# Where VectorE and ScalarE do the scan's steps inside a half: ahead of the eviction, or behind it

### Which function is being tuned?

```python
proj = jnp.einsum('bld,dn->bln', x, w_in)
u_a, z_a, b_c, c_c, h_c, z_c, g_a, g_c = jnp.split(proj, SPLIT_POINTS, axis=-1)
y_a, hr, hi = ssm_branch(u_a, h0_re, h0_im, ...)      # scan; gelu; y * sigmoid(y @ w_glu)
y_a = (y_a * jax.nn.silu(z_a)) @ w_out_a
y_c, new_buf = conv_branch(b_c, c_c, h_c, conv_buf, conv_w)   # b * conv3(c * h)
y_c = (y_c * jax.nn.silu(z_c)) @ w_out_c
merged = jax.nn.sigmoid(g_a) * y_a + jax.nn.sigmoid(g_c) * y_c
out = merged @ w_o
y = layer_norm(DN_ALPHA * x + out)
```

### What was edited?

In the conv and z_a halves of both engines, and in the g halves of ScalarE, the call scan_steps(h) moves from the end of the loop's body to directly behind split(h + 2). VectorE's g halves have this order already. The evictions, which wait for half_done of half h, then stand behind the scan's steps. No instruction is added or taken out.

```diff
 # ScalarE
         for h in range(H_CONV, H_ZA):
             split(h + 2)
+            scan_steps(h)
             n, l = divmod(h - H_CONV, 8)
...
             if l == 7:
                 act.wait_ge(half_done, h + 1)
                 act.activation(two(gate_t[:, :]), halves_of(acc[:, 1]), ACT.Sigmoid).then_inc(z_sig, 1)
-            scan_steps(h)
 
         for h in range(H_ZA, H_G):
             split(h + 2)
+            scan_steps(h)
             if h % 2:
                 n = (h - H_ZA) // 2
                 act.wait_ge(half_done, h + 1)
...
-            scan_steps(h)
 
         for h in range(H_G, H_GLU):
             split(h + 2)
+            scan_steps(h)
             if Y_LOAD < h <= Y_LOAD + NB:
                 y_high(h - Y_LOAD - 1)
...
-            scan_steps(h)
 # VectorE
         for h in range(H_CONV, H_ZA):
             split(h + 2)
+            scan_steps(h)
             n, l = divmod(h - H_CONV, 8)
...
                 dve.tensor_tensor(ct[:, :], ct[:, :], gate_t[:, :], ALU.mult).then_inc(yc_ready, 1)
-            scan_steps(h)
 
         for h in range(H_ZA, H_G):
             split(h + 2)
+            scan_steps(h)
             if h % 2:
...
                 free(n % 2)
-            scan_steps(h)
```

### What did one profiled run look like?

One profiled execution on the slowest core, in us unless ns is written; L12 is line 12 of the kernel. 1 busy time (PEld: TensorE's weight loads), 2 busy tenths in 40 slices (PEclk: granted clock), 3 DMA queues, 4 the chain that ended last, 5 costly groups with the idle time before them and its releaser, 6 DMA issues.

```text
span 1575.3 us, 26995 instructions
## 1 busy us (share of the span) xinstructions
PE 1545.9 (98%) x11690; PEld 1539.2 (98%) x11690; DVE 830.0 (53%) x1177; ACT 444.3 (28%) x582; POOL 189.0 (12%) x348
## 2 busy tenths in 40 slices
PE   8999999999999999999999999999999999999994
PEld 8999999999999999999999999999999999999994
DVE  5977374464463553643633533223733355666887
ACT  4222222222122122222222222133411122333444
POOL 0110040230311311302204113010000000000000
PEclk9999999999999999999999999999999999999997
DMA  9352362452543543634625535344544443555573
GB/s 304 125 152 91 92 166 79 116 158 75 133 133 94 146 117 122 176 109 132 161 83 165 136 115 147 104 156 150 189 141 134 125 127 125 160 187 183 183 221 107
DMA packets 87447, 221.21 MB, mean 140 GB/s; under 512 B 19744, under 2 KB 28576, under 8 KB 87328
## 3 DMA queue, kind: packets, MB, share of 16 engines
q1 hardware_dynamic: 71456, 188.78, 38.6%
q0 software_dynamic: 15872, 30.70, 8.6%
HBM read 186.55 MB, written 28.16 MB: 136 GB/s over the span
## 4 chain that ended last, share of the span: by engine, by line
PE 94%; DVE 3%; SPq 1%; DMA 1%; issue 1%; ACT 0%; DVEq 0%
PE acc L634 91%; SPq L420 1%; DMA w_raw<-in_w 1%; PE s_ps L656 1%; DVE r_all L1495 0%; PE s_ps L680 0%; PE s_ps L682 0%; DVE w_lo L979 0%; DVE r_all L1494 0%; PE s_ps L657 0%; PE s_ps L681 0%; PE s_ps L679 0%; PE k_ps L666 0%; DVE rstd L1488 0%; DVE r_all L1460 0%
## 5 line engine op out<-in xcount | busy, mean ns | idle before, releaser
L634 PE MATMUL acc<-xh,w_hi 128*128 128x288 f32 x2560 | 550.9, 297 | 3.9 <-DVE xl L987 3.7
L634 PE MATMUL acc<-xh,w_lo 128*128 128x288 f32 x2560 | 549.5, 296 | 0.0
L634 PE MATMUL acc<-xl,w_hi 128*128 128x288 f32 x2560 | 549.2, 296 | 0.0
L979 DVE TENSOR_TENSOR w_lo<-w_raw,w_hi 128x1024 fp32r<-128x1024 f32 x263 | 321.8, 1224 | 406.8 <-ACT w_hi L764 405.1
L764 ACT ACTIVATE w_hi<-w_raw 128x1024 fp32r<-128x1024 f32 x263 | 278.0, 1058 | 597.3 <-PE acc L634 578.2
L634 PEld LDWEIGHTS acc<-xh,w_hi 128*128 128x128 f32 x2560 | 412.9, 189 | 6.4 <-DVE w_lo L997 2.3
L634 PEld LDWEIGHTS acc<-xh,w_lo 128*128 128x128 f32 x2560 | 413.4, 188 | 0.0
L634 PEld LDWEIGHTS acc<-xl,w_hi 128*128 128x128 f32 x2560 | 413.4, 188 | 0.0
L634 PE MATMUL acc<-mh,w_hi 128*128 128x288 f32 x512 | 152.2, 297 | 1.0 <-DVEq L983 0.7
L634 PE MATMUL acc<-ml,w_hi 128*128 128x288 f32 x512 | 151.3, 296 | 0.0
L634 PE MATMUL acc<-mh,w_lo 128*128 128x288 f32 x512 | 151.3, 296 | 0.0
(11 more groups left out here) (275 smaller groups left out, 1467.1 us busy)
## 6 DMA issues: line engine op xcount, KB each, us to landing
w_raw<-in_w SPq DMA_DIRECT2D x263, 512.0 KB, 3.8
sg_dram<-out_st SPq DMA_DIRECT2D x32, 288.0 KB, 4.6
v_sw<-v_st POOLq DMA_DIRECT2D x32, 144.0 KB, 3.9
gc_in<-sg_dram SPq DMA_DIRECT2D x16, 288.0 KB, 2.7
sz_in<-sg_dram SPq DMA_DIRECT2D x16, 288.0 KB, 2.7
x_in<-in_xT SPq DMA_DIRECT2D x32, 144.0 KB, 2.2
outT<-o_st SPq DMA_DIRECT2D x32, 144.0 KB, 1.8
mb<-mq_dram POOLq DMA_DIRECT2D x8, 512.0 KB, 6.6
```

The costliest lines, as they stand in the source:

```text
L634: ins = pe.matmul(acc[:, par, t, 0:TH], w, m[:, k0 + k, t * TH:(t + 1) * TH], start=first and k == 0 and n == 0, stop=last and k == KH - 1 ...
L979: dve.tensor_tensor(w_lo[h % NW][:, :], w_raw[:, h % NW, :], w_hi[h % NW][:, :].bitcast(F32), ALU.subtract).then_inc(lo_ready, 1)
```

### How fast was the old version?

| what | value |
|---|---|
| median of three runs | 1577.58 us |
| the profiled execution: its time, its span | 1577.16 us, 1575.3 us |
| TensorE (PE) busy | 1545.9 us, 98% |
| VectorE (DVE) busy | 830.0 us, 53% |
| ScalarE (ACT) busy | 444.3 us, 28% |
| GpSimd (POOL) busy | 189.0 us, 12% |
| mean granted TensorE clock | 0.995 |
| chain that ended last, PE's share | 94% |

### What was predicted before the run?

TensorE, busy 1545.9 of 1575.3 us, was taken to set the time, so only its one wait in block 4 could pay: 1577.6 - 0.7 = 1576.9 us, range 1575.5 to 1578.6.

### Faster or slower?

New time over old: 0.9972, so close to no change.

The kernel takes 1573.15 us after the change (median of 13 runs, 1572.48 to 1575.08) against 1577.58 us before (13 runs beside them, 1576.66 to 1580.4): 4.4 us less, a ratio of 0.9972 with a 95% interval of 0.9964 to 0.9981, which is 3.0 to 5.7 us. That is outside the range that was given. The profiled execution took 1572.84 us, its span is 1571.0 us (4.3 us less), at a mean granted clock of 0.994.

A forecast was written before the change was run, and what follows sets the result against it.

The forecast's parts named there:

- the other six blocks of that line show at most 0.3 us of issue: At s_ps, start of half 7: six blocks' gaps of at most 0.3 us taken as usual issue, no gain there.
- The wait in block 4: Start of half 87: s_ps waited 1.0 us for lbl, claimed as the only TensorE wait behind scan work.
- 1.0 - 0.3 = 0.7 us: Gain claimed at s_ps in block 4: the 1.0 us wait less 0.3 us of usual issue.
- ScalarE's part there has no wait of TensorE behind it: In the g halves: moving ScalarE's scan steps ends no TensorE wait, so no gain was counted there.
- The acc banks: Each bank has about 12.8 us between eviction and next use, claimed to take up evictions about 1 us later.
- The other side that was named: Earlier step's transfer (u_raw or swap) not landed; seven blocks stall 1.0 us each: 1584.6 us; slower by over 0.2%: 0.04.
- An eviction put off by the scan: In odd halves the scan's long step may overrun the half's end by about 1 us, delaying an eviction that much.
- The late stages: The stages that, like the tail, the change was said not to touch; no change of time counted.
- VectorE's line in block 4: Half 85: lcl and two scr operations leave the line, about 2.6 us; ul ready near 592.0 us, ahead of TensorE.

### Why the prediction missed

The prediction was a gain of 0.7 us, 1576.9 us with a range of 1575.5 to 1578.6 us, and a chance of 0.93 that the time stays within 0.2%. The measured gain is 4.4 us (0.28%): 1573.15 us.

**Main cause of the outcome.** In seven of the eight blocks of the state space, and not in one, TensorE stood still at the start of the block's half 7, because it waited for ul, the low part of the block's input u, which VectorE makes in half 6, behind the split of the weights and behind lbl. Two halves earlier, in half 5, the scan's steps stood behind an eviction that waits for that half's end, and split and ul stood behind them. Which engine was late depends on the stage. In the conv stage it was VectorE alone, with lcl and the two scr operations ahead of the gelu (2.6 us). In the g halves it was ScalarE alone, with lbh and uh, the high parts (about 1.5 us), ahead of its w_hi. In z_a it was both. The change puts these steps into the idle time ahead of the eviction. All seven waits vanish: three times 0.51 us (conv), once 1.27 us (z_a) and three times 0.40 us (g), 4.0 us in sum. With only the steps 5 and 21 of a block, which fall on its half 5, put ahead of the eviction, the kernel took 1573.47 us, and TensorE's way from the first k_ps matmul of block 0 to that of block 7 was the 759.3 us of the whole change, within 0.01 us. With all steps but these put ahead, it took 1578.04 us against 1577.36 us, and none of the seven waits got shorter by more than 0.01 us.

**The step that failed: "the other six blocks of that line show at most 0.3 us of issue", taken as the usual cost of that spot.** The wait in block 4, which the profile puts down to lbl, was recognised, and the six pieces labelled "issue" were not only left out of the gain but taken off it ("1.0 - 0.3 = 0.7 us"). They were the same wait. In all seven blocks s_ps, the first matmul of half 7's scan work, started 0.10 to 0.11 us after ul had ended, whatever the label said. The profile names "issue" where the engine waited for nothing that it shows; a gap of 0.16 to 0.27 us whose producer ended 0.1 us before the gap's end is a wait all the same. Two things in the profile spoke against a fixed cost: the first block has the same matmuls at the same place and shows no gap at all, and the gaps have two sizes that go with the stage, 0.27 us in conv and 0.16 us in g halves. One look at when ul ended in any of the six blocks would have found it.

**The second miss: a gap costs more than it shows.** The shown gaps sum to 1.3 + 1.0 = 2.3 us, and 4.0 us came back. Behind each gap the first matmul moved the chain of work by 0.30 us where it moves it by 0.07 us without one, 0.23 to 0.24 us more each time. Of this, 0.17 us is overlap: in the unbroken stream that matmul starts at 266.31 us, ahead of the profiled end of the one before it at 266.48 us, and the idle time that is shown begins only at that end. For block 4 alone the prediction said 0.7 us, and the measured 1.27 us is 1.03 us of gap and 0.24 us of this. By the Trainium skill ("TensorE: Matmul & The Clock Gate", "Step-by-step: what each phase is for") back-to-back matmuls hide the drain of one behind the fill of the next, and an isolated one can't hide it; the trace agrees in direction, with these 0.17 us of overlap that are there in the stream and gone behind a gap.

**The third miss: "ScalarE's part there has no wait of TensorE behind it", said of the g halves.** In them VectorE has the new order already, but before the change it waited 4.82 us for w_hi, which on ScalarE stood behind the eviction, lbh and uh. With the change on ScalarE alone the three blocks of the g halves lost their 0.40 us each and TensorE's way shortened by 1.18 us; with the change on VectorE alone it was 2.66 us. The two sum to 3.84 us against 3.97 us for both: in block 4 both lines are late, and ScalarE's still costs 0.15 us once VectorE's is short.

**What held.** The acc banks took up the evictions that come later: no wait of TensorE for a bank appears after the change. The other side that was named, a step that finds its transfer not landed and holds up its engine, did not come about. An eviction put off by the scan, for which about 1 us was allowed, was put off by 0.44 us in block 1 (VectorE's q_pad operations of half 11 began 33.35 us after the block's first k_ps matmul, 32.91 us before the change) and not at all in block 4. The late stages kept their time: from the last block's first k_ps matmul to the end 651.9 us in both traces. And VectorE's line in block 4 was read rightly: lcl and the two scr operations held 2.6 us of it, and after the change ul ended 1.67 us ahead of the last acc matmul's end, where the prediction's times (near 592.0 against about 593.8 us) make it 1.8 us. That ScalarE's lbh and uh stood in the way there as well was not seen.

**VectorE's order itself costs nothing here.** With the order of before, and only the two scr operations ahead of the gelu put behind ul, the kernel took 1574.55 us against 1577.11 us, and the four blocks where VectorE was late lost 2.65 us, against 2.66 us with the change on VectorE alone. What is paid for is the time from half 5's end to ul against the 6.4 us that TensorE takes for half 6.

### What carries over to other kernels?

When the busiest engine is at 98%, count its small gaps before forecasting a change to what feeds it: a gap that repeats at one spot is a wait until the last producer of that spot is seen to have ended well ahead, and "issue" beside it is not an explanation. Compare the spot with an instance that has no gap (here the first block), and price each gap by the whole stretch with and without it, not by the gap that is shown: one wait here showed no gap and cost 0.15 us. On each engine that feeds it, put the operations that can run now ahead of the one that waits for the bottleneck engine; what that is worth is decided by the single operation the bottleneck engine needs next, and by which engine's line to it is the longer one in that stage.

### What did the runs show of the hardware?

A consumer on TensorE started 0.10 to 0.11 us after the profiled end of the VectorE operation that released it (266.97 to 267.08, 593.78 to 593.88, 594.67 to 594.78, 703.54 to 703.64 us). By the Trainium skill ("Perfetto Trace Analysis", "DVE / Act Engine Instruction (TENSOR_ADD, Activation, etc)") the profiled end is where the write is acknowledged and the semaphore update is sent, and the update becomes visible to the other engines only after that; the trace agrees: these 0.1 us hold that step, and whatever else lies between TensorE's release and its profiled start.

An interruption of TensorE's stream of matmuls cost 0.23 to 0.24 us beyond the idle time that was shown, whether the idle time was 0.16, 0.27 or 1.03 us, at a granted clock of 1.00, which is 2.4 GHz. Where the first s_ps matmul started at 593.88 us, 0.09 us ahead of the profiled end of the matmul before it, no idle time was shown and 0.15 us was lost all the same.

Single executions differed by up to 2.3 us in the start alone (the first k_ps matmul at 159.53 to 161.82 us), more than half of the gain. The distance between two marks in the trace, taken past the start, agreed within 0.01 us between pairs of kernels with the same waits, and showed 1.18 us for the change on ScalarE alone where the times of eleven runs left it open. It is not safe by itself: one execution lost 1.5 us of it to a clock that was granted at 0.50 between 596.5 and 599 us. What brought the clock down stays open: two other kernels had the same 1.03 us wait just ahead of it and kept 1.00.
